# Eight weight casts issued in the first stage instead of in the attention stage of a hybrid decoder block

**Trace summary.** How to read it: one execution, slowest core, us unless ns; L and a number is a source line. 1 busy time by engine, 2 the same in 40 slices (tenths; PEclk the granted TensorE clock), 3 DMA queues, 4 the chain that set the end, 5 groups by cost and what they waited for, 6 DMA issues and landing times.

```text
span 3779.9 us, 63227 instructions; the slowest of 8 cores (3707.3 to 3779.9 us)
## 1 busy us (share of the span) xinstructions
PE 3459.7 (92%) x21496; PEld 1790.6 (47%) x21496; DVE 1470.2 (39%) x2066; ACT 1461.2 (39%) x2830; POOL 890.4 (24%) x962
## 2 busy tenths in 40 slices
PE   6896996999998689899999999999986999999999
PEld 3443664666665344444444444444432444444444
DVE  4553574766666352525343434344341111000100
ACT  5551663656665160615151524243332122222211
POOL 0000241333323031212121221212133222333222
PEclk9998997999999899999999999999998999999999
DMA  9569896898712436354544545453554111111210
GB/s 193 158 160 184 146 122 114 145 138 158 125 52 68 139 92 184 104 177 130 153 154 145 162 134 162 134 170 115 173 182 147 68 56 45 56 51 62 67 45 34
DMA packets 381202, 463.58 MB, mean 123 GB/s; under 512 B 45440, under 2 KB 340224, under 8 KB 379136
## 3 DMA queue, kind: packets, MB, share of 16 engines
q1 hardware_dynamic: 335136, 402.91, 36.1%
q0 software_dynamic: 45760, 56.63, 12.1%
HBM read 465.80 MB, written 91.23 MB: 147 GB/s over the span
## 4 chain that ended last, share of the span: by engine, by line
PE 74%; DMA 6%; DVE 5%; issue 5%; ACT 5%; SPq 3%; another core or an unknown queue 1%; POOL 1%; DVEq 0%; ACTq 0%; POOLq 0%
PE pb L1086 13%; PE pb L1691 12%; PE pb L1674 11%; PE pb L730 7%; PE pb L1179 6%; PE pb L1227 5%; PE pb L772 5%; PE pb L446 3%; PE pb L1245 3%; DMA arena<-xnT_d 3%; ACT arena L1291 2%; DVE arena L849 1%; PE pb L1221 1%; DVE arena L1353 1%; SPq L669 1%
## 5 line engine op out<-in xcount | busy, mean ns | idle before, releaser
L1086 PE MATMUL pb<-arena 128*128 128x512 bf16 x3072 | 710.3, 383 | 22.1 <-ACT arena L1275 8.4
L1086 PEld LDWEIGHTS pb<-arena 128*128 128x128 bf16 x3072 | 299.7, 99 | 378.3 <-issue 40.8
L1674 PE MATMUL pb<-arena 128*128 128x512 bf16 x2048 | 444.8, 380 | 24.7 <-ACT arena L1626 24.7
L1691 PE MATMUL pb<-arena 128*128 128x512 bf16 x2048 | 447.9, 379 | 0.0
L1637 POOL TENSOR_TENSOR arena<-arena 128x512 bf16<-128x512 bf16 x256 | 274.4, 1074 | 618.6 <-ACT arena L1626 618.2
L730 PE MATMUL pb<-arena 128*128 128x512 bf16 (+1 forms) x1728 | 409.4, 380 | 11.1 <-issue 6.1
L643 POOL TENSOR_TENSOR arena<-arena 128x512 bf16<-128x512 f32 x192 | 245.8, 1280 | 539.5 <-ACT arena L796 532.4
L1674 PEld LDWEIGHTS pb<-arena 128*128 128x128 bf16 x2048 | 200.6, 98 | 267.6 <-issue 27.0
L1691 PEld LDWEIGHTS pb<-arena 128*128 128x128 bf16 x2048 | 199.2, 98 | 235.0
L1626 ACT ACTIVATE arena<-pb 128x512 bf16<-128x512 f32 x256 | 152.7, 597 | 391.3 <-PE pb L1674 384.4
L772 PE MATMUL pb<-arena 128*128 128x128 bf16 x3744 | 245.0, 224 | 63.2 <-DMA arena<-xnT_d 49.5
(11 more groups left out here) (114 smaller groups left out, 4574.4 us busy)
## 6 DMA issues: line engine op xcount, KB each, us to landing
arena<-w_in_b SPq DMA_DIRECT2D x128, 1024.0 KB, 6.2
arena<-xnT_d SPq DMA_DIRECT2D x56, 1024.0 KB, 26.8
arena<-wb_b SPq DMA_DIRECT2D x32, 1024.0 KB, 9.7
arena<-out SPq DMA_DIRECT2D x64, 512.0 KB, 3.9
arena<-x_prev SPq DMA_DIRECT2D x32, 512.0 KB, 5.6
arena<-x_main SPq DMA_DIRECT2D x32, 512.0 KB, 4.9
w_in_b<-w_in POOLq DMA_DIRECT2D x8, 2048.0 KB, 28.0
arena<-x_main SPq DMA_DIRECT2D x8, 2048.0 KB, 10.2
```

What stands on the lines that cost most here:

```text
L1086: ins = e.matmul(ps, lhsT=wv_[:, kc, (r % 4) * 128:(r % 4 + 1) * 128], rhs=xnt[i % 2][:, kc, :], start=kc == 0, stop=kc == 7)
L1674: ins = e.matmul(pb[3 + n % 3], lhsT=wup_s[fc // 8][:, kc, fc % 8 * 128:(fc % 8 + 1) * 128], rhs=xn2T[i % 2][:, kc, :], start=kc == 0, sto ...
L1691: ins = e.matmul(pb[n % 3], lhsT=hT[:, kc, sub * 128:(sub + 1) * 128], rhs=wdn_s[kc // 8][:, kc % 8, grp * 512:(grp + 1) * 512], start=kc ...
```

**Old kernel.**

| | before |
|---|---|
| three runs, us | 3762.79, 4012.12, 4182.63 (median 4012.12) |
| profiled execution, us | 3781.42 |
| its span (slowest core, core 7), us | 3779.9 |
| spans of the eight cores, us | 3707.3 to 3779.9 |
| mean granted TensorE clock of the cores | 0.974 to 0.983 |
| TensorE busy | 3459.7 us, 92% |
| DMA traffic | 463.58 MB, mean 123 GB/s |

**Reference program.**

```python
xn = rmsnorm(x, norm1_g)
qa, ka, va, qr, kr, vr, gr, gate_a, gate_b = split(xn @ w_in)      # w_in: (1024, 12800)
qa, ka = rmsnorm_per_head(qa), rmsnorm_per_head(ka)                # 12 heads of 128
for (window, dilation), four heads each in ((128,1), (512,4), (2048,16)):
    o, lse = causal dilated window attention with ALiBi bias
o_a = sum over the three groups of softmax(lse) * o                # (.., 512)
o_r = retention(qr, kr, vr)                                        # 4 heads, chunks of 128, state 256x512
o_r = head_groupnorm(o_r) * silu(gr)                               # (.., 2048)
y = sigmoid(gate_a) * (o_a @ w_proj_a) + sigmoid(gate_b) * (o_r @ w_proj_b)
x = x + y @ w_out
x = x + square(relu(rmsnorm(x, norm2_g) @ w_up)) @ w_down
```

**Change tried.** The first eight casts are issued by GpSimd within the first stage. Cast i waits until TensorE has finished both key matmul groups of step 7 + 3i (`s_rkm` counts two for each of the 32 steps), which is steps 7, 10, ... 28. In the attention stage the list begins with the ninth cast, so that the other twelve are issued at the ends of segments 1 to 12 instead of 9 to 20. Destinations, sources and sizes stay as they were.

```diff
@@ def pool_r(e):
             e.dma_start(out=wv[:, :, i * 512:(i + 1) * 512],
                         in_=w_in_f[:, :, C_VR + i * 512:C_VR + (i + 1) * 512]).then_inc(s_wv, 16)
 
+        for i in range(8):
+            e.wait_ge(s_rkm, 2 * (8 + 3 * i))
+            dst, src, s_ = casts[i]
+            e.dma_start(out=dst, in_=src).then_inc(s_, 16)
+
@@ def pool_a(e):
         after_r(e)
-        left = list(casts)
+        left = casts[8:]
         seg_end = {ni: k for k, (pi, gs, ni, nv) in enumerate(a_seg)}
```

**Estimate beforehand.** The prediction took TensorE to bound the first stage, with the casts' cost lying in DMA time. It summed 25 - 16 - 8 as no change from 3781.4 us and predicted 3785 us, range 3745 to 4050 us.

**Outcome.** The kernel now needs 0.97% more time.

The changed kernel is slower: the ratio of its time to that of the kernel before is 1.0097, 95% interval 1.0075 to 1.0119 (medians 3825.49 and 3760.78 us over 20 runs each, which also hold executions in which one die ran at a lower clock; the ratio leaves those out). 0.97% of 3761 us is 36 us. The profiled execution has a span of 3803.1 us on core 5, after 3779.9 us on core 7; the mean span of the eight cores is 3768.9 us, after 3744.2 us.

A forecast was written before the change was run, and what follows sets the result against it.

The forecast's parts named there:

- What bounds the stage before: First stage, where the casts were to go: TensorE sets the pace, busy 85 us of each 95.
- the price of a cast: Software queue: 8.1 us per MB, so 17 us of all sixteen DMA engines per cast, 136 us for eight.
- Cost in the first stage: First stage: prefetch runs four tiles ahead, so only about 25 us of the casts' DMA time reaches TensorE.
- the remaining 60 us: DMA time beyond the free 75 us, to be paid by spilling into early attention or by slower x tile loads.
- Gain in the attention stage: Attention stage: 16 us from a shorter TensorE wait and about 8 us from casts ending sooner.
- 16 us for one wait: Attention stage: half of TensorE's 31.6 us wait for an xnT_d load was expected to go.
- 8 us for fewer casts: Later attention stage: casts end about eight slots sooner, worth about 8 us over some 200 us.
- The sum 25 - 16 - 8: Whole kernel: first-stage cost less both attention gains, read as no change.
- retention would gain nothing: Retention, after attention: it reads these weights far later, so no gain was forecast.
- The strongest way to end slower: From 70 us casts take half of each DMA engine, x loads lag, 60 us come out in full: about 3860 us.

**Why the prediction was wrong.**

**Main cause.** The kernel became 0.97% slower, about 36 us, because each cast starves the loads of x tiles in the first stage while it is in flight, for longer than the four tile buffers last. A cast of 2 MB was in flight for 15 to 27 us there, with medians of 22 to 25 us on the single cores. The loads from `x_main`, which take 4.5 us in the median without casts, then took 13.9 us and up to 31.3; the loads issued during one cast landed together just after it. The buffers cover about two steps, 17.7 us of work (a step loads two tiles and takes 8.9 us). Each cast cost 7 to 8 us; eight of them made the attention stage start at 394.8 us in place of 339.2 us (mean of the cores), and the attention stage gave only part of that back. Four measurements show the mechanism with four casts. Four whole casts in the first stage moved the start by 31.7 us. The same bytes as halves 27 us apart, each in flight for about 14.5 us, moved it by 1.7 us. With three tile buffers in place of four the four whole casts cost 53.3 us. With three buffers and no casts nothing was lost. With eight casts each one costs about as much as with four (7.0 and 7.9 us), but no run hid eight of them, and a shortage of DMA time stands behind the holes there (below).

**What bounds the stage before, and the price of a cast: right.** The prediction read TensorE as the pace setter, busy 85 of each 95 us, and the software queue's price as 17 us of all DMA engines for a cast. In the run with four whole casts one of them took 73.8% of the engines' time for 24.3 us, 17.9 us. But a busy time of 17 us is not the time that a cast is in flight, which was 24 us. That second number is the one that stands against the buffers. The landing times of the kernel before had it, 22.6 to 53.3 us with a median of 28.0 us for these very casts. The window was read too short, too: the casts were to go out up to about 240 us, but from 75 us on the 21 steps from the first to the last take 187 us even undisturbed, and on core 5 the last went out at 317.5 us.

**Cost in the first stage, forecast 25 us: mis-sized, and the step that failed.** It measured 55.6 us. The prediction took the DMA engines' idle share, about 75 us, as room for the casts, and took the prefetch of four tiles as a reason why little of the remaining 60 us reaches TensorE. The idle share is an average; what counts is whether the loads are served within the buffers' reach. Four casts need 68 us of the 75 us that looked free in 190 us, and still cost 31.7 us as whole casts, but 1.7 us as separate halves. The 60 us that the prediction had to be paid came close to the 55.6 us measured, though it did not tell the holes from a lack of DMA time.

With eight casts both are there. In the changed kernel the DMA engines of core 5 are busy 0.93 of the first 384 us (0.92 to 0.99 on the eight cores), which is 357 us, where the same matmuls took 326 us before. By this estimate some 31 us of the loss stay however eight casts are cut, unless part of them spills into the attention stage. Eight casts in halves, many of them issued 11 us apart so that they overlapped, started attention at 398.2 us, no better than whole ones. Whether eight could be hidden in part by a wider spread wasn't tried.

How the loss divides can be read from two stretches with the same number of matmuls, 0 to 326 us before (core 7) and 0 to 384 us after (core 5), columns: length, busy us of TensorE, its weight loads, VectorE, ScalarE and GpSimd, then granted clock, DMA share and GB/s. Before:

```profile
0.00:326.00 326.00, 260.35 (x1536) 129.15 (x1536) 164.80 (x229) 161.37 (x353) 16.18 (x22) 0.98 0.72 168
```

After:

```profile
0.00:384.00 384.00, 274.68 (x1537) 135.16 (x1538) 166.21 (x229) 161.87 (x353) 20.39 (x30) 0.92 0.93 186
```

The stretch is 58 us longer. 42.3 us of that is TensorE's wait for normalised tiles (41.2 to 83.5 us), and 14.3 us is the same matmuls taking longer: on core 5, after the third to the seventh cast, the granted clock is 0.63 to 0.70 in the 10 to 14 us between the first 24 us of a cast and the next issue, where it was 1.00 from 70 to 290 us before. The lower clock need not have made the stage longer, though. Core 7 of the same execution ran at a clock of 0.81 during the casts. The fourth cast and the time to the fifth, on core 5 and then on core 7:

```profile
178.15:202.15 24.00, 18.85 (x110) 9.05 (x108) 10.20 (x14) 11.61 (x26) 0.51 (x1) 1.00 0.92 153
202.15:211.90 9.75, 7.33 (x36) 3.86 (x37) 5.24 (x7) 3.61 (x10) 0.00 (x0) 0.65 0.63 157
...
178.61:202.61 24.00, 22.91 (x111) 10.18 (x108) 10.62 (x15) 12.53 (x29) 0.52 (x1) 0.81 0.95 188
202.61:209.78 7.17, 5.93 (x35) 3.13 (x36) 4.85 (x7) 2.71 (x7) 0.00 (x1) 0.81 0.49 95
```

Both did 146 matmuls from one cast to the next, in 33.8 and 31.2 us; before they took about 27 us. The core with the lower clock waited less and needed no longer, so here the loads set the pace and not the clock. Over the whole stage, cores 6 and 7, both at 0.81, reached attention at 389.7 and 406.5 us, cores 4 and 5 at 391.7 and 399.4 us.

**Gain in the attention stage, forecast 24 us: the size about right, the reason open.** The stage took 832.1 us before and 797.5 us after, but it varies by itself: with the first stage changed only to three buffers and no casts moved, it took 818.6 us. By the timed runs, 55.6 us lost and 36 us left at the end make about 20 us of gain. The split of the forecast, 16 us for one wait and 8 us for fewer casts, can't be confirmed. TensorE's wait for columns of x fell from 35.6 to 15.4 us on the mean of the cores. Putting these eight casts last in that stage and moving none out of it gave 0.9985 (0.9958 to 1.0012), nothing that can be told from noise. The sum 25 - 16 - 8 on 3781.4 us gives 3782 us where 3785 was written, a slip that decides nothing. That retention would gain nothing was right: all that comes after attention differs by 3.7 us.

**The strongest way to end slower** was told as casts that take half of the DMA engines until the x loads fall below what TensorE eats. The kind was right, and the share larger: one cast took 73.8% of the DMA engines' time and left 16.9% to the loads' queue, so 46 GB/s where the stage moves about 158 GB/s. What was missing was that the end is set by the time in flight against the buffers. Had the 28 us of landing been laid beside the 17.7 us of cover, the estimate would have been a hole of about 28 - 17.7 = 10 us for each of eight casts, up to 80 us in all and clearly more than the gain.

The Trainium skill, page "DMA: Bandwidth & Descriptors", section "Queues, rings and completion order", states that a DMA engine takes turns between its queues packet by packet. The trace agrees in that both queues went on, 87 GB/s for the cast and 46 GB/s for the rest; the share that a turn gives in bytes is read from the trace, and no run here changed the size of packets.

**Left open.** Attention took 801.0 us with four whole casts ahead of it and 828.7 us with the same casts as halves, although its own list of casts was the same. TensorE's wait for columns of x differs by as much, 16.5 and 43.6 us on the mean of the cores. The number of casts in the stage doesn't explain it; how far apart the cores enter the stage goes with it in all eight profiled executions. In the three where they enter 18.9 to 21.6 us apart (the changed kernel, eight casts in halves, four whole casts) attention took 797.5 to 802.8 us; in the five where they enter 8.0 to 12.8 us apart it took 818.6 to 832.1 us. One of these five has four whole casts and three buffers, and so the same list of casts as the one with 801.0 us; there it took 819.8 us. So the spread of the cores is a rival to the smaller number of casts as the source of what attention gave back, and no run tests it. The expectation of 0.6 to 0.9% for four casts in halves rested on a stage of about 800 us; 0.4% was measured.

**What to carry to other kernels.**

Before a bulk DMA is moved into a stage with an idle DMA share, compare the time it is in flight with the work that the stage's load buffers cover: here 24 us against 17.7 us cost 7 to 8 us each time, and 14.5 us against the same cover cost 1.7 us in all for eight pieces. Add up the engines' time as well, since a cut does not make it less. Cut the bulk transfer so that a piece is shorter than the cover, and space the pieces so that no two overlap and the buffers fill again between them. A buffer that is worth nothing in an undisturbed stage (338.4 us with three, 339.2 us with four) can be worth 21.6 us once something else shares the DMA engines.

**What the runs showed that was not expected.**

- A cast on GpSimd's queue left SyncE's queue far less than half: 73.8% of the DMA engines' time against 16.9%, or 87 GB/s written against 46 GB/s, in the same 24 us. The four loads outstanding landed together at its end (issued at 139.4, 142.4, 148.3 and 151.2 us, landed between 160.7 and 164.5 us).
- Right after that cast the same engines moved 321 GB/s, about twice the stage's usual rate, and all four loads had landed within 5 us. Halves 27 us apart leave time for this.
- TensorE's granted clock was lower after the holes. In the ten microseconds after that cast it was 0.66, between the 1.2 GHz level (0.5) and the 2.4 GHz level (1.0), and 1.00 before and after; TensorE had been idle for 4.4 of these ten microseconds.
- In one stretch of the changed kernel two cores of one die ran at a granted clock of 0.81 and the cores beside them at 1.00. From the fourth cast to the fifth both kinds did 146 matmuls, in 31.2 us at 0.81 and in 33.8 us at 1.00, as both waited for loads.
